# Query weights of groups 1 to 3 loaded into dead buffers at the end of the mix stage, and the expert row ring moved onto the raw and split weight buffers

**Profile.** One profiled execution on the slowest core, in us unless ns is written; L12 is line 12 of the kernel. 1 busy time (PEld: TensorE's weight loads), 2 busy tenths in 40 slices (PEclk: granted clock), 3 DMA queues, 4 the chain that ended last, 5 costly groups with the idle time before them and its releaser, 6 DMA issues.

```text
span 2779.5 us, 40575 instructions
## 1 busy us (share of the span) xinstructions
PE 2209.3 (79%) x12572; PEld 1949.4 (70%) x12572; DVE 1995.1 (72%) x3008; ACT 1243.0 (45%) x2130; POOL 2059.4 (74%) x1052
## 2 busy tenths in 40 slices
PE   7998999999999999999998721002334389999997
PEld 7997788888888888999987620002332278888886
DVE  4999652733415348365438999999998889999998
ACT  4435445454454554333531000007997754444443
POOL 4775878989889887787763566787688657788784
PEclk8999999999999999999999965555555599999999
DMA  7542555555555554564445999999899869999997
GB/s 228 165 153 90 181 168 180 196 181 197 181 191 194 189 181 166 169 205 152 157 163 220 411 381 369 388 413 378 343 419 412 331 231 338 331 340 340 341 338 259
DMA packets 232082, 713.84 MB, mean 257 GB/s; under 512 B 17420, under 2 KB 53828, under 8 KB 198848
## 3 DMA queue, kind: packets, MB, share of 16 engines
q1 hardware_dynamic: 168512, 364.08, 38.4%
q0 software_dynamic: 57344, 343.97, 31.3%
q10 hardware_dynamic: 6144, 4.81, 0.6%
HBM read 709.12 MB, written 3.67 MB: 256 GB/s over the span
## 4 chain that ended last, share of the span: by engine, by line
PE 54%; DVE 17%; POOL 13%; issue 11%; DMA 3%; ACT 1%; DVEq 1%; ACTq 0%; POOLq 0%
PE bank L538 16%; PE bank L540 8%; POOL w_lo L425 5%; DVE rows_split L2007 4%; PE bank L1019 4%; PE bank L1021 4%; PE bank L1020 4%; PE bank L543 3%; PE bank L544 3%; PE bank L545 3%; DVE rows_act L2007 2%; POOL rows_split L488 2%; DVE misc L1688 2%; PE misc L1020 2%; PE misc L1021 2%
## 5 line engine op out<-in xcount | busy, mean ns | idle before, releaser
L425 POOL TENSOR_TENSOR w_lo<-raw,w_hi 128x1024 fp32r<-128x1024 f32 x464 | 1131.8, 2460 | 294.1 <-ACT w_hi L1054 293.1
L1054 ACT CAST w_hi<-raw 128x1024 fp32r<-128x1024 f32 x464 | 483.8, 1050 | 638.7 <-PE bank L540 406.6
L503 POOL DMA_INDIRECT vrows<-in_peer_v,ering x256 | 386.5, 1510 | 114.0 <-issue 77.5
L538 PE MATMUL bank<-B,w_hi 128*128 128x512 f32 x1280 | 452.6, 397 | 16.0 <-POOL w_lo L425 7.4
L538 PE MATMUL bank<-A,w_hi 128*128 128x512 f32 x1280 | 447.9, 394 | 1.3 <-DVE A L1606 1.3
L540 PE MATMUL bank<-B,w_lo 128*128 128x256 f32 x1280 | 360.9, 282 | 0.0
L540 PE MATMUL bank<-A,w_lo 128*128 128x256 f32 x1280 | 358.8, 280 | 0.0
L1726 DVE TENSOR_TENSOR sq<-bank,T 128x256 f32<-128x256 f32 x128 | 53.6, 425 | 399.5 <-ACT T L1223 399.5
L543 PE MATMUL bank<-A,w_hi 128*128 128x256 f32 x1152 | 331.8, 288 | 5.9 <-DVE upad L1670 4.7
L544 PE MATMUL bank<-A,w_hi 128*128 128x256 f32 x1152 | 327.7, 285 | 0.0
L545 PE MATMUL bank<-A,w_lo 128*128 128x256 f32 x1152 | 327.6, 284 | 0.0
(11 more groups left out here) (319 smaller groups left out, 4790.3 us busy)
## 6 DMA issues: line engine op xcount, KB each, us to landing
raw<-in_mlp_w SPq DMA_DIRECT2D x128, 1024.0 KB, 5.1
v_raw<-in_peer_v SPq DMA_DIRECT2D x128, 736.0 KB, 6.6
raw<-in_w_in SPq DMA_DIRECT2D x40, 1024.0 KB, 4.9
raw<-in_cc_w_in SPq DMA_DIRECT2D x64, 512.0 KB, 4.7
raw<-in_cc_w_out SPq DMA_DIRECT2D x16, 1024.0 KB, 5.0
raw<-in_w_out SPq DMA_DIRECT2D x16, 1024.0 KB, 5.0
raw<-in_peer_wq SPq DMA_DIRECT2D x16, 1024.0 KB, 22.5
vrows<-in_peer_v,ering POOLq DMA_INDIRECT x256, 6.6
```

The costliest lines, as they stand in the source:

```text
L425: nc.gpsimd.tensor_tensor(w_lo[:, s % 4], raw[:, s // 2, 2 * (s % 2):2 * (s % 2) + 2, :], w_hi[:, s % 4].bitcast(F32), ALU.subtract).then_ ...
L503: pool.indirect_dma_start(vrows[:, j, :], None, a["peer_v"][0], bass.IndirectOffsetOnAxis(ering[:, half, j:j + 1], 0), element_offset=DENS ...
L538: nc.tensor.matmul(bank[m][:].rearrange("p (s t) -> p s t", s=2), wh, both[:, :, kt, :], start=(kt == 0), stop=False)
L1054: nc.scalar.copy(w_hi[:, s % 4], raw[:, s // 2, 2 * (s % 2):2 * (s % 2) + 2, :]).then_inc(hi_done, 1)
```

**Starting point.**

| what | value |
|---|---|
| time, median of 3 (lowest to highest) | 2779.66 us (2779.46 to 2792.06) |
| profiled execution, span | 2779.5 us |
| PE busy | 2209.3 us (79%) |
| DVE busy | 1995.1 us (72%) |
| ACT busy | 1243.0 us (45%) |
| POOL busy | 2059.4 us (74%) |
| moved from and to memory | 713.84 MB, mean 257 GB/s |

**Computes.**

```python
mix = concat([out_pool, out_attn], -1) @ w_out
h = layer_norm(ALPHA * h + mix, ln1_g, ln1_b)
# peer_ffn, in chunks of 128 tokens
qh = (xc @ wq).reshape(PEER_CHUNK, PEER_HEADS, 2, PEER_HALF)       # wq: 2048 x 2048
s1 = einsum('thd,kd->thk', qh[:, :, 0], sub_keys[0])
s2 = einsum('thd,kd->thk', qh[:, :, 1], sub_keys[1])
v1, i1 = top_k(s1, 16); v2, i2 = top_k(s2, 16)
best, pos = top_k(all 256 sums v1 + v2, 16)
expert = take_along_axis(all 256 pairs i1 * 128 + i2, pos)
gate = softmax(best)
act = gelu(einsum('td,thkd->thk', xc, u[expert]))
out = einsum('thk,thkd->td', gate * act, v[expert])
```

**Patch.** The weights of query groups 1, 2 and 3 get buffers of their own: `wq1` over `w_hi` and `w_lo`, `wq2` over `A`, `wq3` over `T` and two pieces of the stage's scratch. Their loads wait for the end of the mix stage (two pieces for its first group). The ring of rows lies in `rows_raw` (slots 0 to 3) and `rows_split` (slots 4 to 7) for all tokens; the first gather waits for query group 0 (it reads `raw`), the first into slot 4 for query group 1 (it reads `wq1`). The query result `qh` keeps two groups instead of four. The turning of the second 128 tokens (`tokens_turned(4)`) goes behind the queries, and the order of the part rows is rotated to match the ring.

```diff
-PART_ROWS = ("s0 s1 s2 s3 r0 r1 r2 r3 " * 2
-             + "s0 s1 s2 s3 x1 x2 r2 r3 " * 2
-             + "s0 s1 s2 s3 x1 x2 x3 s0 s1 s2 s3 x1 x2 x3 x4 s0 "
-             + "s1 s2 s3 x1 x2 x3 x4 s0 s1 s2 s3 x1 x3 x4 s0 s1").split()
+PART_ROWS = ("r0 r1 r2 r3 s0 s1 s2 s3 " * 2
+             + "x1 x2 r2 r3 s0 s1 s2 s3 " * 2
+             + "x1 x2 x3 s0 s1 s2 s3 x1 x2 x3 x4 s0 s1 s2 s3 x1 "
+             + "x2 x3 x4 s0 s1 s2 s3 x1 x3 x4 s0 s1 s2 s3 x1 x3").split()
...
+        wq1 = at("wq1", o_hi, [P, KT, 512])
+        wq2 = at("wq2", o_ah, [P, KT, 512])
+        wq3 = (at("wq3_0", o_t, [P, 8, 512]), at("wq3_8", o_z + 8 * KB, [P, 4, 512]), at("wq3_12", o_z + 24 * KB, [P, 4, 512]))
...
-        def row(t, j):
-
-            if j < RING // 2:
-                return rows_split[:, j, :]
-            return (rows_raw if t else rows_act)[:, j - RING // 2, :]
+        def row(j):
+
+            return (rows_raw if j < RING // 2 else rows_split)[:, j % (RING // 2), :]
...
+            def query_weights(dst, g, first, n):
+
+                sp.dma_start(dst, w_qr[g, :, first:first + n, :]).then_inc(wq_in[g, first // 8][0], 16)
...
+                if g == 2:
+                    sp.wait_ge(bank_done[3], G_MIX + 1)
+                    for i in range(1, 3):
+                        query_weights(wq3[i][:], 3, 4 + 4 * i, 4)
             for c in range(4):
                 chunk(c, w_qr, 0, G_QRY)
-            for g in range(1, 4):
-                G = G_QRY + g
-                for c in range(4):
-                    if c < 3:
-                        sp.wait_ge(sub_used, (G - 1) * 7 + (2 * c + 2))
-                    else:
-                        sp.wait_ge(bank_done[3], G)
-                    sp.dma_start(raw[:, c, :, :], w_qr[g, :, 4 * c:4 * c + 4, :]).then_inc(raw_in[c], 16)
+            sp.wait_ge(bank_done[3], G_QRY)
+            for g, dst in ((1, wq1), (2, wq2)):
+                for first in (0, 8):
+                    query_weights(dst[:, first:first + 8, :], g, first, 8)
+            sp.wait_ge(n_var["ln1"], 1)
+            query_weights(wq3[0][:], 3, 0, 8)
...
+                            if first == 0 and j == RING // 2:
+                                pool.wait_ge(bank_done[3], G_QRY + 2)
                             pool.wait_ge(row_used, (2 * r + half) * RING + (first + j + 1))
...
-                pool.wait_ge(bank_done[3], G_END if t else G_QRY)
+                if t == 0:
+                    pool.wait_ge(bank_done[3], G_QRY + 1)
...
             first_queries(3)
             second_head()
+            queries(1, {})
+            for g in range(2, 4):
+                queries(g, {2: key_scores(g - 1)})
+            key_scores(3)()
             tokens_turned(4)
-            queries(G_QRY + 1, {})
-            for g in range(2, 4):
-                queries(G_QRY + g, {2: key_scores(g - 1)})
-            key_scores(3)()
...
-            dve.wait_ge(hn_ok, 8)
+            dve.wait_ge(hn_ok, 4)
             expert_dots(0, 0, 1)
```

More of the change, by code:

```diff
@@ L171, in build, with query_weight @@
         vnat = at("vnat", o_t + 8 * KB, [P, NT, HEADS * P])
-        qh = at("qh", o_z, [P, KT, TOK])
+        qh = at("qh", o_z, [P, KT // 2, TOK])
+        wq1 = at("wq1", o_hi, [P, KT, 512])
+        wq2 = at("wq2", o_ah, [P, KT, 512])
+        wq3 = (at("wq3_0", o_t, [P, 8, 512]), at("wq3_8", o_z + 8 * KB, [P, 4, 512]), at("wq3_12", o_z + 24 * KB, [P, 4, 512]))
+        def query_weight(g, k):
+            if g < 3:
+                return (wq1, wq2)[g - 1][:, k, :]
+            return wq3[0][:, k, :] if k < 8 else wq3[k // 4 - 1][:, k % 4, :]
         hnat = at("hnat", o_z + 16 * KB, [P, NT, D])
@@ L219, in build @@
         rows_split = at("rows_split", o_hi, [P, RING // 2, D])
-        rows_act = at("rows_act", o_ah, [P, RING // 2, D])
         rows_raw = at("rows_raw", o_raw, [P, RING // 2, D])
-        def row(t, j):
-            if j < RING // 2:
-                return rows_split[:, j, :]
-            return (rows_raw if t else rows_act)[:, j - RING // 2, :]
+        def row(j):
+            return (rows_raw if j < RING // 2 else rows_split)[:, j % (RING // 2), :]
         part_row = {**{f"s{j}": rows_split[:, j, :] for j in range(4)}, **{f"r{j}": rows_raw[:, j, :] for j in range(4)},
@@ L307, in build @@
         gb_in, var_ok, rt_ok, y_ok, y_out = sems("gb_in", "var_ok", "rt_ok", "y_ok", "y_out")
+        wq_in = {(1, 0): (consts_in, 16 * 11), (1, 1): (rows_in, 32), (2, 0): (cst2_in, 16), (2, 1): (brow_out, 16),
+                 (3, 0): (poolw_in, 16), (3, 1): (wt_in, 64)}
         class Steps:
@@ L378, in _ @@
                     chunk(c, w_pr, g, G_PROJ + i)
-            with sp.Fori(0, 4) as g:
+            def query_weights(dst, g, first, n):
+                sp.dma_start(dst, w_qr[g, :, first:first + n, :]).then_inc(wq_in[g, first // 8][0], 16)
+            for g in range(4):
                 for c in range(4):
-                    chunk(c, w_mx, g, g + G_MIX)
+                    chunk(c, w_mx, g, G_MIX + g)
+                if g == 2:
+                    sp.wait_ge(bank_done[3], G_MIX + 1)
+                    for i in range(1, 3):
+                        query_weights(wq3[i][:], 3, 4 + 4 * i, 4)
             for c in range(4):
                 chunk(c, w_qr, 0, G_QRY)
-            for g in range(1, 4):
-                G = G_QRY + g
-                for c in range(4):
-                    if c < 3:
-                        sp.wait_ge(sub_used, (G - 1) * 7 + (2 * c + 2))
-                    else:
-                        sp.wait_ge(bank_done[3], G)
-                    sp.dma_start(raw[:, c, :, :], w_qr[g, :, 4 * c:4 * c + 4, :]).then_inc(raw_in[c], 16)
+            sp.wait_ge(bank_done[3], G_QRY)
[4 more added lines that the diff above has]
+            query_weights(wq3[0][:], 3, 0, 8)
             def value_rows(i, slot):
@@ L456, in gather @@
                         for j in range(RING):
+                            if first == 0 and j == RING // 2:
+                                pool.wait_ge(bank_done[3], G_QRY + 2)
                             pool.wait_ge(row_used, (2 * r + half) * RING + (first + j + 1))
                             pool.sem_inc(passed, 1)
-                            pool.indirect_dma_start(row(t, j), None, table,
+                            pool.indirect_dma_start(row(j), None, table,
                                                     bass.IndirectOffsetOnAxis(ering[:, half, j:j + 1], 0)
@@ L831, in tokens_turned @@
                     if r >= 4:
-                        pe.wait_ge(hn_ok, r - 3)
-                    if r >= 6:
-                        pe.wait_ge(key_ok, SCORED.index((r - 6, 0, 1)) + 1)
+                        pe.wait_ge(key_ok, SCORED.index((r % 2, 2 + (r - 4) // 2)) + 1)
                     for i in range(4):
@@ L842, in score @@
                 for i in range(first, first + n):
-                    last = nc.tensor.matmul(dst[:, (i - first) * P:(i - first + 1) * P], qh[:, i, t * P:(t + 1) * P],
+                    last = nc.tensor.matmul(dst[:, (i - first) * P:(i - first + 1) * P], qh[:, i % 8, t * P:(t + 1) * P],
                                             subT[:, i % 2, :], start=True, stop=True)
@@ L864, in work @@
                     pe.wait_ge(bank_free[3], G_QRY + g + 2)
-                    pe.wait_ge(hn_ok, 8)
+                    pe.wait_ge(hn_ok, 4)
                     if g != 2:
@@ L881, in first_queries, with queries @@
                                                 start=(k == 0), stop=(k == KT - 1))
-                        if m == 3 and k % 2 and k < KT - 1:
-                            last.then_inc(sub_used, 1)
                         if k == KT - 1:
                             last.then_inc(bank_done[m], 1)
-            def queries(G, hooks):
+            def queries(g, hooks):
                 for s in range(SUBS):
@@ L891, in queries @@
                         hooks[s]()
-                    pe.wait_ge(n_out["ln1"], 2 * s + 2)
-                    pe.wait_ge(raw_in[s // 2], (G + 9) * 16)
+                    if s % 4 == 0:
+                        landed, before = wq_in[g, s // 4]
+                        pe.wait_ge(landed, before + (32 if g == 3 and s else 16))
                     for m in range(4):
                         if s == 0:
-                            pe.wait_ge(bank_free[m], G + 1)
+                            pe.wait_ge(bank_free[m], G_QRY + g + 1)
                         for k in range(2):
@@ L899, in queries @@
                             last = nc.tensor.matmul(bank[m][:, 0:TOK],
-                                                    raw[:, s // 2, 2 * (s % 2) + k, m * P:(m + 1) * P],
+                                                    query_weight(g, kt)[:, m * P:(m + 1) * P],
                                                     X[:, kt, :], start=(kt == 0), stop=(kt == KT - 1))
@@ L903, in queries @@
                             last.then_inc(bank_done[m], 1)
-                    if s < SUBS - 1:
```

(9 more changed lines are left out.)

**Estimate beforehand.** From about 1480 us on, choices and dots on DVE were taken to bound the kernel, not the queries. The terms summed as 2780 - 6 + 17 + 10 = 2801 us; predicted 2800 us, 2788 to 2809.

**Effect.** Slower: a run takes 0.79% more time than it did.

The changed kernel takes 2803.14 us (median of 7 runs), the kernel before 2779.47 us on the same chip: a ratio of 1.0079, 95% interval 1.0058 to 1.0100. The profiled execution has a span of 2801.4 us, 21.9 us more than the one of before.

A forecast was written before the change was run, and what follows sets the result against it.

The forecast's parts named there:

- the 37.7 us stall of group 1 for its weights: On TensorE in the query stage: group 1's weights hold it up 37.7 us, but DVE bounds the kernel there.
- both new waits: Fifth row gathered only after query group 1, up to 17 us; x4 four part rows sooner behind the alpha product, 10 us.
- a score wait of 3.75 us and some 2 us of row waits: On DVE: early loads remove about 4 us of late scores and perhaps 2 us of later row waits.
- the sum: Whole kernel: 2780 - 6 + 17 + 10 = 2801 us.
- the fifth row comes 16 us late, and the eighth 17: Ring slots 4 to 7 wait for group 1: fifth dot starts near 1532 instead of 1515.8, about 17 late by the eighth.
- DVE's net delay of 11 us: Net of the 6 us saved, DVE is some 11 us late, and ACT's chain of one-hot quads goes with it.
- the reuse order of x4: x4 as part row 42, not 46: four more rows queue behind the second alpha product, 2.53 us each, 10 us.
- the likeliest case: Whole kernel: 2800 us, 2788 to 2809, with chance 0.80 of slower and 0.15 of within 0.5%.
- The strongest way to the other side: Slack in the dots and parts absorbs row waits, leaving only the saved 6 us: 2774 us; faster had chance 0.05.

**Why the prediction was right.**

The main cause of the 0.8% is the ring of gathered rows: four of its eight slots were laid over the early-loaded weights of query group 1, so the fifth gather waits until TensorE has used them. With groups 1 to 3 placed so that no slot lies on their weights, DVE's wait of 15.1 us for the fifth row vanished and the stretch from the first query matmul to the first value matmul fell from 810.8 to 795.1 us. The second cause, worth 7 to 9 us, is the order in which the row buffers are reused: x4, an extra buffer that a product on TensorE (the second alpha product) must free first, comes four rows sooner among the last rows of the second tokens, as part row 42 and not 46.

Point by point:

- That DVE, not the queries, bounds the stage, so that the 37.7 us stall of group 1 for its weights is worth little. Right. The stall went away (group 1 now runs 27.6 us without a break) and with both new waits taken out the stretch is only 9.2 us shorter than before; up to the gelu of the first tokens' dots it is 5.9 to 7.2 us, where about 6 us (a score wait of 3.75 us and some 2 us of row waits) had been put in the sum. Up to there DVE's row waits fell from 3.5 us to 1.4 to 1.6 us, and the second of its two waits for scores was gone.
- That the fifth row comes 16 us late, and the eighth 17. Right: DVE waits 15.13 us for the fifth and 16.9 us for rows five to eight together. The parts of the sum held as well: group 0 ends at about 1499 us (1495 assumed, and the whole stretch starts 3.4 us later), four tiles of 6.9 us predicted group 1's length (27.64 us measured), and the gather issued at 1528.70 reached its dot at 1534.32, 5.6 us later against 6.4 assumed. The Trainium skill, in "DMA: Bandwidth & Descriptors", section "Anatomy of one DMA — SWDGE (gpsimd) path", gives 2.0 us plus the bytes at 436 GB/s for one DMA on that path, an estimate of 4.4 us for 1 MB; the trace's 5.6 us are counted from the start of the issue, 4.7 us remain from its end (it shows 0.93 us), and the trace's number is the one that counts here.
- That DVE's net delay of 11 us passes through to ACT's chain. Right: ACT's gelu of the first dots comes 10.8 us later after the first query matmul than before.
- That the reuse order of x4 costs four rows, 10 us, on the path. Right in kind, a little large. The alpha product does come behind the dot of part row 38, and behind ACT's gelu, for which DVE waits there (7.8 us before, 7.2 after): the gather of x4 goes out 20.2 us after that dot starts before the change and 19.5 us after it. Behind this wait DVE has seven other rows to take until x4 before the change, and three after it. In the kernel before with x4 alone moved to row 42 the stretch grew by 7.1 us (8.3 from the gelu on), and after the change the part behind the gelu is 7.7 us longer. From the dot with x4 to the last dot, four more rows took 9.3 us (56.0 us after, 46.7 before), but that dot came 1.5 us sooner after the gelu than before.
- The sum gave 2801 us, the likeliest case 2800; the median is 2803.14. That they meet so closely is partly luck. The stretch itself grew by 18.5 us where the terms add to 21, as the x4 term is 1.4 to 2.9 us too large; the rest of the 23.7 us between the medians lies outside the stretch. In the profile of after 3.4 us of it stand before the first query matmul, but that start lies anywhere from 1458 to 1477 us in the profiles of this case, so no cost of the change is shown there.
- That there are two new waits. The change has a third, of the first gather for query group 0, that the prediction left out: the gather goes out 6.7 us later after the first query matmul, but DVE's first dot doesn't, so it costs nothing.
- The strongest way to the other side was that slack takes the row waits up. There is none for these two: each, taken out by itself, shortened the stretch, by 15.7 us for the fifth row and by 8.4 us for x4.

**What to carry to other kernels.**

A load moved out of a busy stretch into an idle one is worth the waits of the bounding engine that it ends, not the waits of the engine that uses the data: here a stall of 37.7 us on TensorE was worth 6 to 9 us of the stretch from the first query matmul to the first value matmul, and in whole times, with both new waits taken out, a gain that isn't clear of noise (ratio 0.9983, interval 0.9961 to 1.0004). Before buffers are called dead, list who wants that memory next and on which engine; with group 1's weights over memory that no row used, and group 3's there after it, the gain stayed and the 15.7 us went. And where a ring of prefetched rows is reordered, find the slot with a release of its own (here x4, freed by one product on TensorE) and count how many rows stand between that release and its first use.

**What the runs showed of the hardware.**

POOL issued gathers of 1 MB at three paces, read from start times alone. Into free slots at the start of a stage they came every 1.24 us (1499.11, 1500.35, 1501.59 us with no slot on group 1's weights). With the ring full they came every 2.2 us (1559.87, 1562.06, 1564.27 us after the change): each goes into a slot that one of DVE's dots gives back, and those dots started 2.2 us apart (1556.45, 1558.66, 1560.87 us). With rows still under way, into slots that had been free for 6 us and more, they came every 2.5 us (1541.43, 1543.92, 1546.40 us after the change); what held these back was not tested. The four rows issued from 1528.70 to 1532.42 us became ready for DVE 2.5 us apart at the end (dots at 1538.03, 1540.51, 1542.99), which is the pace of the DMA engines at 425 GB/s in that stretch (1540 to 1560 us), not that of POOL: a burst issued late lands late as a whole.
